# RWKV tiles: one filler piece moved ahead of the second half's state product, and the next tile's tanh ahead of an evacuation

**Profiler page.** The page is one execution under the profiler, slowest core; times in us unless marked ns, Lnnn a source line. Parts: engine busy times, 40 slices in busy tenths (PEclk is TensorE's granted clock), DMA queues, the critical chain, the costliest instruction groups (busy, mean ns, idle before and its releaser), DMA issues.

```text
span 1294.8 us, 32222 instructions
## 1 busy us (share of the span) xinstructions
PE 1242.9 (96%) x14052; PEld 1137.2 (88%) x14052; DVE 776.7 (60%) x1509; ACT 434.9 (34%) x801; POOL 374.8 (29%) x395
## 2 busy tenths in 40 slices
PE   5899999999999999999999999999999899999997
PEld 4898999999998989999898989899985798898884
DVE  6486738383465748383746657482635569887222
ACT  7122122222333425352524334252536221132211
POOL 7227566473031302122131313021110143353000
PEclk8999999999999999999999999999989999999998
DMA  8341344443351323232222223132234775455221
GB/s 238 85 123 49 105 110 116 124 129 99 94 150 48 102 65 103 65 102 65 79 78 85 83 67 98 45 90 69 72 139 128 196 247 164 116 188 171 98 73 41
DMA packets 167725, 139.08 MB, mean 107 GB/s; under 512 B 34143, under 2 KB 156688, under 8 KB 167456
## 3 DMA queue, kind: packets, MB, share of 16 engines
q1 hardware_dynamic: 157314, 119.69, 31.2%
q10 hardware_dynamic: 10270, 17.32, 4.3%
HBM read 91.36 MB, written 42.34 MB: 103 GB/s over the span
## 4 chain that ended last, share of the span: by engine, by line
PE 75%; DVE 11%; ACT 5%; issue 2%; DMA 2%; SPq 0%; ACTq 0%; DVEq 0%
PE f_ps L364 12%; PE f_ps L366 11%; PE f_ps L365 11%; PE proj_ps L364 4%; PE proj_ps L366 4%; PE q L2398 4%; PE proj_ps L365 4%; PE q L366 3%; PE q L365 3%; PE q L364 3%; DVE early L2101 2%; PE f_ps L2287 2%; PE q L2402 2%; ACT L1445 1%; PE q L2466 1%
## 5 line engine op out<-in xcount | busy, mean ns | idle before, releaser
L364 PE MATMUL f_ps<-h_hi,fw_hi 128*128 128x384 f32 (+1 forms) x968 | 332.9, 344 | 6.4 <-DVE early L2097 3.8
L366 PE MATMUL f_ps<-h_hi,fw_lo 128*128 128x384 f32 (+1 forms) x968 | 316.4, 327 | 0.0
L365 PE MATMUL f_ps<-h_lo,fw_hi 128*128 128x384 f32 (+1 forms) x864 | 281.5, 326 | 0.0
L1370 POOL TENSOR_TENSOR fw_lo<-fw,fw_hi 128x1024 fp32r<-128x1024 f32 x46 | 110.4, 2401 | 514.9 <-ACT fw_hi L1430 514.9
L364 PEld LDWEIGHTS f_ps<-h_hi,fw_hi 128*128 128x128 f32 x968 | 182.1, 188 | 17.0 <-issue 5.6
L366 PEld LDWEIGHTS f_ps<-h_hi,fw_lo 128*128 128x128 f32 x968 | 182.3, 188 | 0.0
L365 PEld LDWEIGHTS f_ps<-h_lo,fw_hi 128*128 128x128 f32 x864 | 162.4, 188 | 1.7 <-issue 1.7
L1445 ACT ACTIVATE f_out<-f_ps 128x384 f32<-128x384 f32 (+1 forms) x108 | 51.0, 473 | 223.4 <-PE f_ps L366 216.9
L364 PE MATMUL proj_ps<-h_hi,fw_hi 128*128 128x384 f32 (+1 forms) x336 | 113.6, 338 | 1.1 <-PEq L230 1.1
L365 PE MATMUL proj_ps<-h_lo,fw_hi 128*128 128x384 f32 (+1 forms) x336 | 110.4, 329 | 0.0
L366 PE MATMUL proj_ps<-h_hi,fw_lo 128*128 128x384 f32 (+1 forms) x336 | 110.3, 328 | 0.0
(11 more groups left out here) (446 smaller groups left out, 2612.4 us busy)
## 6 DMA issues: line engine op xcount, KB each, us to landing
fw<-in_w_in_dram SPq DMA_DIRECT2D x50, 512.0 KB, 4.4
projected<-f_out SPq DMA_DIRECT2D x72, 192.0 KB, 2.3
f_out<-projected SPq DMA_DIRECT2D x48, 192.0 KB, 2.6
projected<-proj_out SPq DMA_DIRECT2D x16, 544.5 KB, 4.5
raw<-projected SPq DMA_DIRECT2D x7, 838.5 KB, 6.5
projected<-f_out SPq DMA_DIRECT2D x36, 160.0 KB, 1.8
branch_z<-projected ACTq DMA_DIRECT2D x8, 544.0 KB, 4.8
xt<-in_x_prompt_dram SPq DMA_DIRECT2D x8, 512.0 KB, 5.6
```

The source lines that it names most:

```text
L364: pe.matmul(out, whi, xhi, start=first, stop=False)
L365: pe.matmul(out, whi, xlo, start=False, stop=False)
L366: return pe.matmul(out, wlo, xhi, start=False, stop=last)
L1370: pool.tensor_tensor(wlo[:, g % 2], wst[:, g % 2], whi[:, g % 2].bitcast(F32), ALU.subtract).then_inc(fw_lo, 1)
```

**Starting point.**

- median of 3 runs: 1297.24 us (1295.69 to 1300.66)
- profiled execution: 1296.58 us, span 1294.8 us, granted TensorE clock 0.985
- TensorE matmuls (PE): 1242.9 us, 96%
- TensorE weight loads (PEld): 1137.2 us, 88%
- VectorE (DVE), ScalarE (ACT), GpSimd (POOL): 776.7, 434.9, 374.8 us (60%, 34%, 29%)
- chain that ended last, by engine: PE 75%, DVE 11%, ACT 5%, issue 2%, DMA 2%
- 395 to 985 us (RWKV tiles): weight loads of L2238 waiting for L1455 (tanh): 6.1 us in 8 times
- 395 to 985 us: TensorE's own longest wait: 1.3 us

**Computes.**

```python
h = rmsnorm(x, g_pre)
s5_x, s5_z, rw_p, rw_z, pl_x, pl_z, gate_cols = jnp.split(h @ w_in, IN_SPLITS, axis=-1)
...
pm = pf + (prev - pf) * mu
r, k, v, lw, la = jnp.split(pm, RWKV_SPLITS, axis=-1)
w_log = -jax.nn.softplus(-(w0 + jnp.tanh(lw) @ w_w2)) - 0.5
decay = jnp.exp(-jnp.exp(w_log))
a = jax.nn.sigmoid(a0 + la @ w_a2)
...
def step(s, inp):
    r_t, w_t, k_t, v_t, kk_t, a_t = inp
    sa = jnp.einsum('bhvk,bhk->bhv', s, -kk_t)
    s = s * w_t[:, :, None, :] + sa[..., None] * (kk_t * a_t)[:, :, None, :] + v_t[..., None] * k_t[:, :, None, :]
    return s, jnp.einsum('bhvk,bhk->bhv', s, r_t)
```

**Modification.** The filler count ahead of the second half's state product `S1` becomes 36 in place of 35, so that the count ahead of the output products `O`, which was 36 already, finds nothing left to issue. The tanh is taken out of `gates` into a function of its own, which is called ahead of the evacuation for stage `O`. The work is otherwise the same.

```diff
 BEFORE = {"A": 8, "X0": 11, "XT0": 14, "X1": 16, "XT1": 18, "X2": 20, "XT2": 22, "X3": 24, "XT3": 26,
-          "X4": 28, "Z0": 30, "S0": 32, "Z1": 33, "S1": 35, "O": 36, "ssq": 40, "ON": 42, "end": 48}
+          "X4": 28, "Z0": 30, "S0": 32, "Z1": 33, "S1": 36, "O": 36, "ssq": 40, "ON": 42, "end": 48}
...
-                def gates(t):
-                    i, fv, T = t.i, t.fv, t.T
+                def tanh(t):
+                    i, T = t.i, t.T
                     act.wait_ge(ev["pm"], i + 1)
                     if i:
                         act.wait_ge(ev["lora_mm"], i)
                     act.activation(tw[:, 0:T], pms[i % 2][0:64, 12, 0:T], ACT.Tanh).then_inc(ev["tanh"], 1)
+
+                def gates(t):
+                    i, fv, T = t.i, t.fv, t.T
                     act.wait_ge(ev["lora_mm"], i + 1)
...
+                    if t.prompt:
+                        tanh(Tile(e, i + 1, i + 1 < TILES))
                     evacuate("O")
                     if t.prompt:
                         gates(Tile(e, i + 1, i + 1 < TILES))
...
                 evacuate_to(HEAD["tanh"])
+                tanh(Tile(e, 0, True))
                 gates(Tile(e, 0, True))
```

**Predicted.** The prediction took TensorE, busy for 96% of the span, to bound the kernel. Over eight prompt tiles, 2 us from the switch and 1 to 2 us from the tanh summed to 3 us less: 1294.3 us, range 1291.5 to 1297.3.

**Outcome.** The kernel needs nearly the same time, 0.25% more.

| | before | changed |
|---|---|---|
| median of 18 runs each | 1299.07 us (1295.69 to 1303.09) | 1301.77 us (1299.24 to 1308.59) |
| ratio, 95% interval | | 1.0025 [1.0013, 1.0037], that is 1.7 to 4.8 us more |
| profiled execution | 1296.58 us, span 1294.8 us | 1304.18 us, span 1302.4 us |

The two profiled executions lie further apart than the medians.

What follows compares the result with a forecast made beforehand.

Steps and rivals of the forecast that it cites:

- One excursion into filler less gives 0.25 us a tile: On TensorE, once per prompt tile: removing one switch into filler and back saves about 0.25 us, 2 us in all.
- the state product next to the output products: On TensorE: the state product followed directly by the similar output products was estimated some 0.05 us shorter.
- The early tanh gives 0.1 to 0.25 us a tile: At the low-rank product that reads the tanh: an earlier tanh saves 0.1 to 0.25 us a tile, 1 to 2 in all.
- The state product comes 0.9 us later, the squared keys end at 487.9 in place of 487.00, and 1.5 us are left to the product that needs them: On VectorE: keys follow the state product about 0.9 us later, yet end 1.5 us before the product at 489.44.
- The strongest way to the other side is that VectorE hands something on late: VectorE, delayed by the late state, hands on normalised output or next features late; TensorE waits 0.5 us a tile: about 1301 us.

**Why the prediction was wrong.**

The forecast was 3 us less (0.2%); measured were 0.25% more. Filler below is the projection that TensorE works on between the dependent products of a tile, an excursion is one switch into it and back, and the norm product is the one that reads the squared keys. The main cause of the measured 0.25% is that GpSimd's subtraction for a new block of weights now starts 0.16 us ahead of VectorE's squaring of the next tile's keys and holds it up: 2.74 us in place of 0.69. TensorE's norm product waits 0.8 us for it in seven of eight tiles, 5.7 us in all. With GpSimd alone told to wait until the keys are squared, and all else as in the change, the ratio to the kernel before went from 1.0025 [1.0013, 1.0037] to 0.9984 [0.9975, 0.9994].

Point by point:

- *One excursion into filler less gives 0.25 us a tile.* Right in kind, too small. Without the collision it is 0.34 us: from norm product to norm product of two neighbouring tiles it is 70.62 us before and 70.28 us with GpSimd waiting. The term that was mis-sized is the state product next to the output products. It was put at 0.05 us and measured 0.14 us: the two together take 1.55 us now, where the state product took 0.61 us before filler and the output products 1.08 us. The last matmuls of the one and the first of the other now start in turn, from 488.91 on; that this saves the 0.14 us is a reading of the trace, which no run tests by itself.

- *The early tanh gives 0.1 to 0.25 us a tile.* Wrong: with the tanh moved alone the ratio was 0.9999 [0.9988, 1.001]. The low-rank product starts 1.05 to 1.06 us after the bonus sum whether the tanh has ended 0.4 us or 3.4 us ahead of it. The weight load whose wait the profile puts down to the tanh (6.1 us in eight times) waits 6.1 us in eight times with the tanh early too: that wait lay wholly under the bonus sum's matmuls.

- *The state product comes 0.9 us later, the squared keys end at 487.9 in place of 487.00, and 1.5 us are left to the product that needs them.* This step failed. The keys did shift by one piece, but the step took their duration for fixed at 0.69 us and GpSimd's work for staying where it was. It is not only the keys' products that hang on the order of filler and state product: the end of the filler unit releases ScalarE, whose rounding releases GpSimd. The state product went one piece back and the unit's end went ahead of it, so GpSimd came from 3.31 to 1.63 us after the state product, onto the keys at 1.79. The room was too large as well: the step left the norm product at its old place, though the saved excursion brings it forward. With GpSimd waiting, 1.21 us lie between the end of the squared keys (487.67) and the norm product (488.88), not 1.5.

- *The strongest way to the other side is that VectorE hands something on late.* The engine was right; the piece of work and the reason were not. That 1301 us was named and 1301.77 measured is luck in part: it named 0.5 us of waiting a tile, 4 us in all, with nothing saved and counted from 1297.24 us, while what came is a norm product 0.89 us late in seven tiles less 0.34 us saved in each, counted from 1299.07. It was given as a way by lateness alone, and with the state product as late as in the change but GpSimd out of the way TensorE waits for nothing that VectorE makes.

The trace of the kernel before held the warning. One line of VectorE there, the negated means, is far too long for its size:

```profile
488.19 2.02 DVE L1985 TENSOR_SCALAR gneg<-gsum 128x8 f32<-128x8 f32 x1
```

Eight elements a partition take 2.02 us, and it ends at 490.21, 0.02 us after GpSimd's subtraction (487.84 and 2.35). The same operation takes 0.17 us in the changed kernel, where the squared keys have taken the blow. In the kernel before it is as long, 2.01 to 2.02 us, in each of the eight tiles. The collision was always there; the change moved it from an operation that TensorE never waited for to one with 1.2 us of room, and it holds that one up by 2.05 us.

The sum nearly closes in the trace. From norm product to norm product:

```profile
560.08 1.13 PE L2247 MATMUL q<-alpha_rho,ones_bd 128*128 128x512 f32 x2
...
630.70 1.12 PE L2247 MATMUL q<-alpha_rho,ones_bd 128*128 128x512 f32 x2
```

```profile
564.47 1.12 PE L2253 MATMUL q<-alpha_rho,ones_bd 128*128 128x512 f32 x2 [0.82 <-DVE alpha_rho L1784]
...
635.74 1.13 PE L2253 MATMUL q<-alpha_rho,ones_bd 128*128 128x512 f32 x2 [0.82 <-DVE alpha_rho L1784]
```

```profile
559.18 1.12 PE L2255 MATMUL q<-alpha_rho,ones_bd 128*128 128x512 f32 x2
...
629.46 1.13 PE L2255 MATMUL q<-alpha_rho,ones_bd 128*128 128x512 f32 x2
```

The kernel before needs 70.62 us, the changed one 71.27, the one with GpSimd waiting 70.28. The hold-up of 2.05 us less the room of 1.21 makes the norm product some 0.84 us late; from the first low-rank product to the norm product it is 1.98 us in the changed kernel and 1.09 before, 0.89 more. Less the saved 0.34 that is 0.55, which is what the filler piece moved alone shows (71.17 us). The other 0.10 us of the changed kernel's 0.65 lies in the rest of the tile and stays open. The wait of filler for ScalarE's evacuation in that kernel (0.15 us, in six tiles) does not explain it: the tile without this wait is as long (71.27), and the one tile of the kernel before that has it is as long as its neighbours (70.62 against 70.64). Over all eight tiles, from the norm product ahead of the first to the one at the end of the eighth, the trace shows 4.42 us more for the change and 3.03 us less with GpSimd waiting. The timed medians differ by 2.7 us more and 1.7 us less, with 1.7 to 4.8 more and 0.8 to 3.2 less as the intervals.

**What to carry to other kernels.**

Before work is reordered on the bottleneck engine, follow what each moved piece releases, over two engines if need be, and lay the released work beside what runs there on the others: not only waits but durations change. A VectorE operation whose duration is many times that of its like, and which ends with a GpSimd operation, is a sign of such a collision, which a reordering can move onto one that matters; one wait on the GpSimd side, placed behind the operation that matters, was worth 0.4% here (ratio 1.0025 against 0.9984). The wait of a weight load is no loss by itself: here all of its 0.76 us a tile lay under matmuls that still ran.

**What the runs showed of the hardware that was not expected.**

In these traces VectorE's squaring and GpSimd's subtraction do not share the time in which they meet: the one that starts first keeps its length, and the other ends only after it. At the end of the changed kernel's eighth tile, where the keys are those of the 64 sample tokens and half as many, VectorE was first, by 0.11 us. VectorE's and GpSimd's timelines there:

```profile
919.08 0.42 DVE L1784 TENSOR_TENSOR alpha_rho<-kk_b 128x256 f32<-128x256 f32 x1
...
920.21 1.53 DVE L1991 TENSOR_SCALAR gneg<-gsum 128x8 f32<-128x8 f32 x1
```

```profile
919.19 2.52 POOL L1370 TENSOR_TENSOR fw_lo<-fw,fw_hi 128x1024 fp32r<-128x1024 f32 x1 [18.17 <-ACT fw_hi L1430]
```

The squared keys keep their 0.42 us and GpSimd takes 2.52 us where it takes 2.35 alone; the negated means, begun under GpSimd's subtraction, then end 0.03 us after it (921.74 and 921.71). The one held up does not need its whole length after the other's end: the squared keys end 0.55 us after GpSimd (0.69 alone), GpSimd 2.21 us after the squared keys (2.35 alone), and the small negated means of the kernel before 0.02 us after GpSimd (0.17 alone), each 0.14 or 0.15 us short of it. A sum over rows that VectorE reads from PSUM was not held up: with GpSimd waiting for the keys, `gsum` kept its 0.75 us for two although GpSimd's subtraction began ahead of the second (487.81 against 487.92).

The Trainium skill has this on the page "SBUF — State Buffer", section "Who interferes with whom": a VectorE instruction with two inputs in SBUF contends with a GpSimd instruction that reads SBUF. By the section "SBUF: two separate sides" of the same page of the Trainium skill, whichever of the two starts first keeps the ports that both share for the whole instruction. The traces here agree for the squared keys, whose two inputs lie in SBUF, in both orders: 2.74 us in place of 0.69 when GpSimd was first, 2.52 in place of 2.35 when VectorE was.

Second, one excursion of TensorE from the products on quarters of the array (64 by 64) into filler and back cost 0.34 us here. By the rows it is 0.11 us to enter filler, 0.1 us to leave it (0.24 us from the last filler matmul of the kernel before to the output products, against 0.14 to 0.15 from one filler matmul to the next) and the 0.14 us by which the state product and the output products are shorter side by side:

```profile
485.97 0.31 PE L366 MATMUL f_ps<-h_hi,fw_lo 128*128 128x320 f32 x1
486.21 1.15 PE L2402 MATMUL q<-neg_z,ab_rb 64*64 64x64 f32 x32
```
